# Moving a normalisation factor from the input rows to the block results in the first phase of a long kernel

## The edit

The first phase leaves the factor out of its input rows. A row is split as soon as it is there: the high part is the row times the gain (ScalarE, `scaled_hi`, existing), the rest the same less the high part (VectorE, `scaled_lo`, existing), each in turn with the squares and their sum. TensorE does the first block alone (`alone`, existing) behind 16 fillers, with the sums over partitions in front of its last row, and then the second block, with the spread in front of its fifth row. The factor is kept in the last tile of the phase's result until that is written. VectorE multiplies each block's result by it on the way out of PSUM (into `rec` and `gb`) and so releases the accumulators; ScalarE's bias and GELU then work in place on SBUF.

```
--- before.py
+++ after.py
@@ hawk_in @@
+        rstd = prod[:, KR - 1, :]
@@ tensor @@
-                norm_pe(pe, nc, g, tmp)
-                paired(pe, nc, g, first, KD, xh, xl, (banks(g, 0), banks(g, 2)), tail=lambda: gates(0))
+                alone(pe, nc, g, first, KD, xh, xl, banks(g, 0), lead=16, between=lambda: sums_pe(pe, nc, g), last_at=KD - 1).then_inc(g.block_done.sem, 1)
+                pe.wait_ge(g.w_split.sem, first + 2)
+                def spread(kt):
+                    if kt == KD // 2:
+                        spread_pe(pe, nc, g, tmp)
+                product(nc, g, 1, KD, xh, xl, banks(g, 2), ready=spread)
+                gates(0).then_inc(g.block_done.sem, 1)
@@ scalar @@
-                normed_act(act, nc, g, tmp, xh)
+                for kt in range(KD):
+                    if kt >= 2:
+                        act.wait_ge(g.sq_used.sem, g.sq_used.base + kt - 1)
+                    act.wait_ge(g.src_loaded[kt].sem, 16)
+                    nc.scalar.activation(tmp.sq[:, kt % 2, :], g.h[:, kt, :], ACT.Square).then_inc(g.sq_ready.sem, 1)
+                    scaled_hi(nc, g, "norm_mix0", xh, kt)
+                act.wait_ge(g.ms_ready.sem, g.ms_ready.base + 1)
+                nc.scalar.activation(tmp.root[:], tmp.ms[:], ACT.Sqrt).then_inc(g.root_ready.sem, 1)
+                act.wait_ge(g.bc_done.sem, g.bc_done.base + 1)
+                nc.scalar.activation(rstd, flat(banks(g, 6)), ACT.Copy).then_inc(g.rstd_ready.sem, 1)
                 with act.Fori(0, KR) as j:
-                    act.wait_ge(g.block_done.sem, j * 2 + (first + 1))
-                    act.wait_ge(g.xc_ready.sem, j + g.xc_ready.base)
-                    act.wait_ge(g.rec_pad.sem, g.rec_pad.base + 1)
-                    nc.scalar.activation(rec[:, 3:3 + T], flat(banks(g, 0)), ACT.Identity,
-                                         bias=col(g, "b_rec", j)).then_inc(g.acc_free.sem, 1)
+                    act.wait_ge(g.acc_free.sem, j * 2 + (first + 1))
+                    nc.scalar.activation(rec[:, 3:3 + T], rec[:, 3:3 + T], ACT.Identity, bias=col(g, "b_rec", j)).then_inc(g.hhi_ready.sem, 1)
...
-                    nc.scalar.activation(gb, flat(banks(g, 2)), ACT.Gelu_apprx_tanh,
-                                         bias=col(g, "b_gb", j)).then_inc(g.acc_free.sem, 1)
+                    act.wait_ge(g.acc_free.sem, j * 2 + (first + 2))
+                    nc.scalar.activation(gb, gb, ACT.Gelu_apprx_tanh, bias=col(g, "b_gb", j)).then_inc(g.sg_ready.sem, 1)
@@ vector @@
-                normed_dve(dve, nc, g, "norm_mix0", tmp, xh, xl)
+                for kt in range(KD):
+                    dve.wait_ge(g.sq_ready.sem, g.sq_ready.base + kt + 1)
+                    if kt == 0:
+                        ins = nc.vector.tensor_copy(g.sumsq[:], tmp.sq[:, 0, :])
+                    else:
+                        dve.wait_ge(g.sq_used.sem, g.sq_used.base + kt)
+                        ins = nc.vector.tensor_tensor(g.sumsq[:], g.sumsq[:], tmp.sq[:, kt % 2, :], ALU.add)
+                    ins.then_inc(g.sq_used.sem, 1)
+                    scaled_lo(dve, nc, g, "norm_mix0", xh, xl, kt)
+                norm_dve(dve, nc, g, tmp, summed=True)
+                dve.wait_ge(g.rstd_ready.sem, g.rstd_ready.base + 1)
                 def convolve(j):
                     dve.wait_ge(g.block_done.sem, j * 2 + (first + 1))
-                    dve.wait_ge(g.acc_free.sem, j * 2 + (first + 1))
+                    nc.vector.tensor_tensor(rec[:, 3:3 + T], flat(banks(g, 0)), rstd, ALU.mult).then_inc(g.acc_free.sem, 1)
+                    dve.wait_ge(g.hhi_ready.sem, j + (g.hhi_ready.base + 1))
...
                 def gate_input(j):
+                    dve.wait_ge(g.block_done.sem, j * 2 + (first + 2))
+                    nc.vector.tensor_tensor(gb, flat(banks(g, 2)), rstd, ALU.mult).then_inc(g.acc_free.sem, 1)
                     dve.wait_ge(g.a_ready.sem, j + (g.a_ready.base + 1))
...
-                    dve.wait_ge(g.acc_free.sem, j * 2 + (first + 2 - 2 * before))
+                    dve.wait_ge(g.sg_ready.sem, j + (g.sg_ready.base + 1 - before))
                     nc.vector.tensor_tensor(flat(prod[:, bass.ds(j - before, 1), :]) if before else prod[:, j, :], th, gb, ALU.mult).then_inc(g.prod_ready.sem, 1)
```

More of the change, by code:

```diff
@@ L501, in _ @@
             def _(dve):
-                nc.vector.memset(rec[:, 0:3], 0.0).then_inc(g.rec_pad.sem, 1)
+                nc.vector.memset(rec[:, 0:3], 0.0)
                 ch.link(dve, nc.vector.tensor_scalar(z, lam, -1.0, None, ALU.mult))
@@ L558, in hawk_in @@
         norm_advance(g)
-        for s_, n in ((g.lam_abs, 1), (g.lam_exp, 1), (g.sp_ready, 1), (g.rec_pad, 1), (g.xn_ready, KD), (g.xhi_ready, KD),
+        for s_, n in ((g.lam_abs, 1), (g.lam_exp, 1), (g.sp_ready, 1), (g.hhi_ready, KR), (g.sg_ready, KR), (g.xhi_ready, KD),
                       (g.x_split, KD), (g.xc_ready, KR), (g.rch_ready, KR), (g.rc_split, KR), (g.r_ready, KR),
@@ L2961, in make_signals @@
     g.sp_ready = signal("sp_ready")
-    g.rec_pad = signal("rec_pad")
     g.xc_ready = signal("xc_ready")
```

## The computation

```
xn  = x * rsqrt(mean(x*x, over the 1024 features) + 1e-6) * norm_mix
gx  = xn @ w_in + b_in                      # w_in: 1024 x 2560
gate, rec = split(gx)                       # 1280 columns each
gate = gelu(gate)
rec  = causal convolution over 4 tokens (rec), per column
r, i = sigmoid(rec @ wa + ba), sigmoid(rec @ wx + bx)   # ten diagonal blocks of 128
a = exp(-8 r softplus(-lam));  b = sqrt(1 - a*a) * i * rec
h = recurrence h[t] = a[t] h[t-1] + b[t]
x = x + (h * gate) @ w_out + b_out
```

## The kernel as it stood

| | us |
|---|---|
| median of 3 runs | 4047.43 (4045.07 to 4050.34) |
| profiled execution | 4053.7 |
| its span (first to last instruction) | 4051.9 |
| TensorE busy | 3759.0 (93%) |
| VectorE busy | 1650.2 (41%) |
| GpSimd busy | 1329.8 (33%) |
| ScalarE busy | 1009.8 (25%) |

### Profiler output for the unedited kernel

The page is one execution under the profiler, slowest core; times in us unless marked ns, Lnnn a source line. Parts: engine busy times, 40 slices in busy tenths (PEclk is TensorE's granted clock), DMA queues, the critical chain, the costliest instruction groups (busy, mean ns, idle before and its releaser), DMA issues. The chain is left out here.

```text
span 4051.9 us, 61483 instructions
## 1 busy us (share of the span) xinstructions
PE 3759.0 (93%) x26257; PEld 2960.7 (73%) x26257; DVE 1650.2 (41%) x1817; ACT 1009.8 (25%) x1235; POOL 1329.8 (33%) x989
## 2 busy tenths in 40 slices
PE   5999999999999889988888799999999999877888
PEld 4776788888877567777777577888888778763567
DVE  5554332231234652226666443213223544258452
ACT  3543110000013552334544311100001320141221
POOL 1342233333332133333333123333333323473242
PEclk9999999999999999998898799999999999988899
DMA  2111111111111132321121111111111102100211
GB/s 84 41 41 39 38 47 47 47 47 47 47 44 60 56 132 94 120 78 65 40 76 49 68 43 46 47 47 47 47 47 42 63 26 88 48 1 1 83 42 68
DMA packets 59509, 221.89 MB, mean 55 GB/s; under 512 B 6592, under 2 KB 6976, under 8 KB 58816
## 3 DMA queue, kind: packets, MB, share of 16 engines
q1 hardware_dynamic: 53568, 198.22, 14.2%
q10 hardware_dynamic: 5760, 20.97, 1.3%
HBM read 181.42 MB, written 37.75 MB: 54 GB/s over the span
## 5 line engine op out<-in xcount | busy, mean ns | idle before, releaser
L149 PE MATMUL ps<-xh,whi 128*128 128x512 f32 x4160 | 1327.5, 400 | 65.4 <-POOL wlo L119 11.6
L149 PE MATMUL ps<-xl,whi 128*128 128x512 f32 x4160 | 1317.0, 398 | 0.0
L149 PE MATMUL ps<-xh,wlo 128*128 128x512 f32 x4160 | 1316.7, 397 | 0.0
L149 PEld LDWEIGHTS ps<-xh,whi 128*128 128x128 f32 x4160 | 784.0, 190 | 279.4 <-issue 25.9
L149 PEld LDWEIGHTS ps<-xl,whi 128*128 128x128 f32 x4160 | 787.4, 189 | 190.5
L149 PEld LDWEIGHTS ps<-xh,wlo 128*128 128x128 f32 x4160 | 787.1, 189 | 190.5
L116 POOL TENSOR_TENSOR gap<-ones 128x1 f32<-128x1 f32 x258 | 64.3, 249 | 2255.9 <-PE ps L149 2161.9
L119 POOL TENSOR_TENSOR wlo<-wraw,whi 128x1024 fp32r<-128x1024 f32 (+3 forms) x258 | 646.2, 2505 | 21.5
L117 POOL TENSOR_SCALAR whi<-wraw 128x1024 fp32r<-128x1024 f32 (+3 forms) x258 | 288.4, 1118 | 0.0
L610 DVE TENSOR_TENSOR h<-ps,h 128x1024 f32 x56 | 68.6, 1225 | 418.6 <-PE ps L149 418.6
L687 ACT ACTIVATE sq<-sq 128x1024 f32<-128x1024 f32 x44 | 46.7, 1061 | 763.0 <-DVE sq L701 763.0
(11 more groups left out here) (430 smaller groups left out, 3831.5 us busy)
## 6 DMA issues: line engine op xcount, KB each, us to landing
wraw<-w_ffn_in SPq DMA_DIRECT2D x88, 512.0 KB, 3.3
rw_next<-rw_kept SPq DMA_DIRECT2D x40, 512.0 KB, 5.6
wraw<-w_ffn_out SPq DMA_DIRECT2D x32, 512.0 KB, 3.3
rw_kept<-rw_stage SPq DMA_DIRECT2D x24, 512.0 KB, 2.6
rw_kept<-rw_stage ACTq DMA_DIRECT2D x24, 512.0 KB, 2.6
wraw<-w_ple SPq DMA_DIRECT2D x16, 640.0 KB, 3.9
wraw<-w_b_in SPq DMA_DIRECT2D x18, 512.0 KB, 3.2
wraw<-w_hawk_in SPq DMA_DIRECT2D x10, 640.0 KB, 3.8
```

Source lines behind the costliest of these rows:

```text
L149: last = nc.tensor.matmul(acc[:, hf, :], w[:, s, c:c + P], x[:, kt, hf * HALF:(hf + 1) * HALF], start=start and kt == 0 and n == 0, stop=s ...
```

## Expected

Bound: waits in the start, then a ring through the other engines in the loop. Start 18.4 us earlier, loop 0, tail unchanged: 4053.7 to 4035.3 profiled, 4029.0 as median; own range 4026 to 4033, 8 in 10 4025 to 4040.

## On the chip

Faster: a run takes 0.51% less time than it did.

The changed kernel takes 4026.73 us (median of 4 runs, 4022.55 to 4030.83) beside 4048.89 of the kernel before (4 runs): ratio 0.9949, 95% interval 0.9937 to 0.9961. That is 0.5% or some 21 us; 4029.0 us and a gain of 18.4 were forecast.

What follows compares the result with a forecast made beforehand.

Steps and rivals of the forecast that it cites:

- the ring of a pass: Loop: convolution, split, recurrence end, sigmoids, tanh, exp, three VectorE products set the 27.15 us pass, not TensorE's 25.67.
- The pace of the rows: First block: VectorE alternates addition and split at 2.46 us per row; first split ends 21.05, last addition 37.05.
- The sums, the spread, the copy: Start: sums over partitions 2.3 us (4.25 the other end), spread 1.88 to 48.4, ScalarE's copy 1.02 to 49.5.
- Rival A: First block fed in pieces leaves TensorE at half clock: 5.1 us lost, 13.3 won, 4034.1 us; chance 14%.
- The convolution and the first gates: Start: product 1.23, chain 8.2, gates start at 59.1 after TensorE stands 5.2, take 4.60 at fallen clock, end 63.7.
- The gate branch's product: Each pass: VectorE product between the recurrence and L535, where VectorE is idle 7.17 us; no cost.
- The recurrent branch's product: Each pass: product delays ScalarE's bias and L525 by 0.3 us, covered by GpSimd's L119; cost 0, at most 11.2.
- rival B: Passes: recurrent product on the ring, uncovered or delaying L119; 7.2 us won, 4040.2 us; chance 10%.
- C: Rival, passes: both products and handoffs on the ring, 23.0 us over nine passes against 18.4; 4052.0 us, chance 3%.
- D: Rival, first pass: limited by something that does not move, a load or the weights' split; nothing won, 4047, chance 5%.
- The passes: Nine loop passes: change of 0 taken, 27.1 to 27.2 us each; a gain excluded as no operation leaves the ring.
- The sum: Whole kernel: 18.4 us earlier from the start, loop 0, tail and later phases moved as a whole; 4029.0 us, chance 68%.

Runs made afterwards that it cites:

- the start alone: Changed kernel with the old passes (ScalarE empties PSUM, factor applied nowhere), against the kernel before: ratio 0.9929 (0.9905 to 0.9953), phase end 325.72.
- both edits: Changed kernel with spread before the second block's third row and gate-convolution product ahead of VectorE's exp wait, against the kernel before: 4014.44 us, ratio 0.9924.
- the early spread alone: Changed kernel with the spread in front of the second block's third row instead of the fifth, against the kernel before: ratio 0.9941, phase end 322.87.
- the early gate input: Changed kernel with the product of input gate and convolution result ahead of VectorE's wait for exp, against the kernel before: ratio 0.9932, passes 26.30 to 26.33.

## Looking back

### Why the prediction was right

*The bound.* The start and the ring of a pass were named as the two things to look at, and both hold: the start alone gives all of the gain, and a pass follows the ring in both directions (28.3 when its cover is taken away, 26.3 when one of VectorE's products behind exp is taken off it). The chain in the earlier trace rows sums to some 3% of the span, not 4%; nothing rests on that.

*The pace of the rows.* This term was mis-sized: 2.46 was taken, 2.33 was measured. The 2.46 came from a pair of operations of which one waits: L291 may overwrite a buffer only when VectorE's own split, right ahead of it, has read it to the end.

```profile
45.44 1.22 DVE L286 TENSOR_TENSOR xl<-sum_of_squares,xh 128x1024 fp32r<-128x1024 f32 x1
```

That split ends at 46.66, and L291 starts at 46.70. In the new order there is no such wait: L310 starts at 24.15, before the end of L539 (23.01 + 1.22 = 24.23). Over the six pitches that the sum takes, 0.13 each make 0.8 us. The first split also ended 0.3 earlier than was taken (20.77 for 21.05), and the convolution and its gates gave 0.3 back. Together that is, to 0.1 us, the difference of the start (19.3 for 18.4).

*The sums, the spread, the copy.* 2.2, 1.88 and 1.02 were measured for 2.27, 1.88 and 1.02: TensorE, fed in pieces, was at 2.4 GHz. Rival A is out: after the first 3.7 us at a mean of 0.54, the granted clock was 1.00 to the end of the fed stretch. The rule on short idle spots (the Trainium skill, "TensorE: Matmul & The Clock Gate", section "A second HAM failure mode: psum-queue depth-cycling") is not borne out by this stretch, a piece of a row at every 2.33. By the view that gave the 70% of the earlier trace rows, TensorE was busy there for 9.08 of 11.80 us, 77%; the 57% of the prediction came from 1.40 per row and was not the same measure.

*The convolution and the first gates.* 48.41 to 58.17 is 9.8; 1.23 + 8.2 + 0.1 was 9.5. L549 took 0.81 for the 0.7 that was taken, and the handoff to ScalarE's bias another 0.1. The stand was 5.27 for 5.2 and the gates 4.64 for 4.60: the clock fell, as it was taken to.

*The gate branch's product.* Covered, as said; even four are.

*The recurrent branch's product.* Covered, as said, but closer than said: L525 was put 0.3 later and came 0.8 later, because VectorE begins the product 0.42 after L563 and not at once, and ScalarE's bias took 1.16 instead of 1.09 and its handoffs the rest. L119 covered a delay of 0.79, and 0.05 or less is left. So the mechanism was right, but that the product cost nothing was partly luck: another tenth on VectorE or ScalarE would have come out in every pass. One of the signs named for B was even there (L549 starts 4.35 after L563, over the 4.0), while the passes grew no longer. The experiment with the product twice shows rival B's price once the cover is gone. C is out by VectorE's wait of 5.70, and D by the 20.1 us.

*The passes.* 0 was taken and 1.0 us won. A gain had been excluded, wrongly: no operation left the ring, but two handoffs of it got shorter (from the end of exp to L535: 144.47 to 144.57 before, 124.95 to 124.98 now; from the end of L545 to the load in front of the sigmoids: 0.17 before, 0.11 now). Why they did is not shown.

*The sum.* 18.4 forecast, 20.1 in the phase by the traces: 0.9 more in the start, 1.0 in the passes, and 0.3 less at the border to the next phase. The runs give some 21; the difference lies within what the other phases vary by. The prediction's own range, 4026 to 4033, was a little wider than its terms: 1.8 below and half of 5.1 above give 4027.2 to 4031.6. The measured 4026.73 lies in the first and not in the second.

### What to carry to other kernels

A normalisation factor that is one number per column of the moving operand can be left out of it and put on the results; what it bought here is that products start before the statistics are known: TensorE's first row came 23.5 us earlier, and 19.3 of that were left at the end of the first gates, as the later part of the start still waits for the factor. Before two operations are put on a loop, find the ring that sets its pass and the operation that covers the new ones, and work out how much of the cover is left, with the length of the covered operation when nothing holds it: here 0.05 us or less of 0.79. Judge a change of 20 us in 4000 by the stretch where it acts, since the rest of the kernel varies by 15.

### What the runs showed of the hardware

A stand of TensorE of 1.6 us in front of the gates left its clock at full speed in passes 2 to 8 of the changed kernel; behind one of 2.81 to 2.85, where the recurrent product was done twice, the gates ran at a lower clock every time (4.45 to 5.29 us). At 2.4 to 2.5 us both were seen: full clock with both edits (2.82 for the gates) and a fall with the early spread alone (4.19).

The operation from SBUF to SBUF with one input (L525, now L549) took 0.81 us with GpSimd idle (50.96). Where it began 0.3 us or more before the end of GpSimd's weight split L119, it ended 0.54 to 0.56 behind that end and took up to 2.75 us; where it began 0.05 to 0.09 before that end, with the early gate input, it took 0.81. VectorE's products with one input from PSUM were not held: 1.22 to 1.23 us beside GpSimd's work or without it.
